# Eight places for the first two modulation vectors, and ten small transfers moved behind a later load

### What does this kernel compute?

```python
c_act = jax.nn.silu(c)
for l in range(DEPTH):
    mod = (c_act @ w_ada[l] + b_ada[l]).reshape(b, N_MOD, 1, D_MODEL)
    sh1, sc1, g1, sh2, sc2, g2, sh3, sc3, g3 = [mod[:, i] for i in range(N_MOD)]
    h = modulated_norm(x, norm_g[l, 0], sh1, sc1)
    x = x + 0.5 * g1 * swiglu(h, ffn_wg[l, 0], ffn_wu[l, 0], ffn_wd[l, 0])
    h = modulated_norm(x, norm_g[l, 1], sh2, sc2)
    ...
def modulated_norm(x, g, shift, scale):
    return rmsnorm(x, g) * (1 + scale) + shift
def swiglu(h, wg, wu, wd):
    return (jax.nn.silu(h @ wg) * (h @ wu)) @ wd
```

### What was edited?

The eight quarters of the first two vectors get a place each (`first_ada`), in tiles that are unused at that time. Their loads carry no wait; two are issued ahead of the 17 small row transfers, and the up weights go ahead of the last quarter. Only 256 columns of the constants are loaded at the start. The other columns, the pooling and router weights, their biases and a gain (ten transfers) are issued behind the load of the mixer's unit 2, and TensorE and VectorE wait for them right behind `ffn0`, GpSimd ahead of the pooling. TensorE multiplies ten products of zeros ahead of each of quarters 1 to 3 of the second vector and sixteen behind its turn. Two semaphores of the router become one.

```diff
@@ build
+        first_ada = [ada_raw[:, 0, :], ada_raw[:, 1, :], plain_over("mhi"), plain_over("mlo"), first_w[GATE][3],
+                     plain_over("hidhi0"), split_area["whi2"], split_area["wlo2"]]
...
-        waste = plain_over("hidhi0"), ar(4096, 2048)
+        waste = first_ada[5], ar(4096, 2048)
...
+        first_ada_landed = [sem("first_ada_landed23"), sem("first_ada_landed45")] + [sem(f"first_ada_landed{i}") for i in (6, 7)]
+        landed_with = [(ada_landed[0], 16), (ada_landed[1], 16), (first_ada_landed[0], 32), (first_ada_landed[0], 32),
+                       (first_ada_landed[1], 32), (first_ada_landed[1], 32), (first_ada_landed[2], 16), (first_ada_landed[3], 16)]
@@ SyncE
-            small(xin, a["x"][0].rearrange("(t p) d -> p t d", p=P), "x_landed")
-            small(cst[:, :], const_dram[:, 0:late_at], "const_landed")
+            small(xin, a["x"][0].rearrange("(t p) d -> p t d", p=P), "start_landed")
+            small(cst[:, 0:2 * P], const_dram[:, 0:2 * P], "start_landed")
+
+            def first_ada_loads(lo, hi):
+                for i in range(lo, hi):
+                    v, r = divmod(i, 4)
+                    sp.dma_start(first_ada[i].rearrange("p (k n) -> p k n", k=2),
+                                 a["w_ada"][0][r * 256:(r + 1) * 256, v * D:(v + 1) * D].rearrange("(k p) n -> p k n", p=P)
+                                 ).then_inc(landed_with[i][0], 16)
+
+            first_ada_loads(0, 2)
             sp.wait_ge(sem("rows_cleared"), 1)
...
-            for v in range(2):
-                vector_loads(v, (0, 1))
-                load(v, 0, kxn((a["ffn_wg"], a["ffn_wu"])[v][0, 0], 0, CH))
-                vector_loads(v, (2, 3))
+            first_ada_loads(2, 4)
+            load(0, 0, kxn(a["ffn_wg"][0, 0], 0, CH))
+            first_ada_loads(4, 7)
+            load(1, 0, kxn(a["ffn_wu"][0, 0], 0, CH))
+            first_ada_loads(7, 8)
             load(2, 0, a["ffn_wd"][0, 0][0:CH, :].rearrange("(k p) n -> p k n", p=P))
-            small(poolw[:, :, :], a["pool_w"][0].rearrange("g c d -> c g d"))
...
             for u in range(12):
                 load_unit("mix0", u)
+                if u == 2:
+                    small(cst[:, 2 * P:late_at], const_dram[:, 2 * P:late_at], "small_landed")
+                    small(poolw[:, :, :], a["pool_w"][0].rearrange("g c d -> c g d"))
+                    small(wrout[:, :, 0:NG], a["w_router_group_2"][0].rearrange("(k p) g -> p k g", p=P))
+                    for g in range(NG):
+                        small(wrout[:, :, NG + EG * g:NG + EG * g + EG],
+                              a["w_router_expert_2"][0, g].rearrange("(k p) e -> p k e", p=P))
+                    small(brout[:, 0:NG], a["b_router_group_2"].to_broadcast([P, NG]))
+                    small(brout[:, NG:NG + NE], a["b_router_expert_2"].rearrange("l g e -> l (g e)").to_broadcast([P, NE]))
+                    small(gdeal[:, :], a["ffn_norm_2"][0].rearrange("(p k) -> p k", p=P))
@@ GpSimd
-            wait("const_landed", 16)
+            wait("start_landed", 32)
...
             wait("pool_in_ready", 2)
+            wait("small_landed", 16 * 10)
@@ TensorE
-            wait("x_landed", 16)
-            wait("const_landed", 16)
+            wait("start_landed", 32)
...
             def ada_quarter(r, n, v_before=None):
                 i = r % 2
-                pe.wait_ge(ada_landed[i], (n + 1) * 16)
+                first_vectors = isinstance(v_before, int) and v_before < 2
+                if first_vectors:
+                    rows_ = first_ada[4 * v_before + r]
+                    pe.wait_ge(*landed_with[4 * v_before + r])
+                else:
+                    rows_ = ada_raw[:, i, :]
+                    pe.wait_ge(ada_landed[i], (n - 2) * 16)
...
+            wait("zeros_ready")
             wait("cact_ready")
             ada_half(0, 0)
             pe.wait_ge(sem("lam_exp"), 1)
             first_norm_sums()
             ada_half(0, 1)
             ada_turn(0)
-            ada_vector(1)
+            for r in range(4):
+                if r:
+                    keep_clock(10)
+                ada_quarter(r, 2 + r // 2, 1)
             ada_turn(1)
+            keep_clock(16)
...
-            wait("zeros_ready")
             chunked("ffn0", 2)
+            wait("small_landed", 16 * 10)
@@ VectorE
-                    dve.wait_ge(ada_landed[i], v * 32 + (16 * (r // 2) + 16))
+                    dve.wait_ge(ada_landed[i], (v - 2) * 32 + (16 * (r // 2) + 32))
...
             chunked("ffn0", 2)
+            wait("small_landed", 16 * 10)
             add_output("ffn0", mod(0, 2), half=True, vectors=3)
             norm(ng(0, 1), mod(0, 3), mod(0, 4), vectors=5)
```

More of the change, by code:

```diff
@@ L510, in vector_loads @@
                     ada_load(v // NMOD, v % NMOD, r, 2 * v + r // 2)
-            for v in range(2):
-                vector_loads(v, (0, 1))
-                load(v, 0, kxn((a["ffn_wg"], a["ffn_wu"])[v][0, 0], 0, CH))
-                vector_loads(v, (2, 3))
-            load(2, 0, a["ffn_wd"][0, 0][0:CH, :].rearrange("(k p) n -> p k n", p=P))
-            small(poolw[:, :, :], a["pool_w"][0].rearrange("g c d -> c g d"))
[L519 to L525, removed]
+            first_ada_loads(2, 4)
[3 more added lines that the diff above has]
+            first_ada_loads(7, 8)
+            load(2, 0, a["ffn_wd"][0, 0][0:CH, :].rearrange("(k p) n -> p k n", p=P))
             def dense(stage, layer, j, ada):
@@ L846, in ada_quarter @@
                         mm = pe.matmul(ps[32 * j:32 * j + 32, 6, 0:T], cact[:, k:k + 1].to_broadcast([P, 32]),
-                                       ada_raw[:, i, kk * D + j * T:kk * D + (j + 1) * T],
+                                       rows_[:, kk * D + j * T:kk * D + (j + 1) * T],
                                        start=(k == 0), stop=(k == KT - 1))
@@ L1118, in _ @@
             wait("pooled")
-            wait("small_landed", 16 * 9)
+            pass
             for j, b in enumerate((0, 6)):
@@ L1899, in _ @@
             expert_silu(0)
-            wait("router_max")
+            wait("router_exp_in")
             act.activation(rt[:, 64:72], rt[:, 56:64], ACT.Exp).then_inc(sem("router_exp"), 1)
-            wait("router_two")
+            wait("router_exp_in")
             act.activation(rt[:, 130:132], rt[:, 128:130], ACT.Exp).then_inc(sem("router_exp"), 1)
@@ L2480, in _ @@
             first_best(gl, gbest, gcand, ghot, c_("rank")[:, 8 - NG:8], NG)
-            dve.tensor_tensor(r_(56, NG), gl, spread(gbest, NG), ALU.subtract).then_inc(sem("router_max"), 1)
+            dve.tensor_tensor(r_(56, NG), gl, spread(gbest, NG), ALU.subtract).then_inc(sem("router_exp_in"), 1)
             link(dve.tensor_scalar(gcand, ghot, 1.0, -MASKED_OUT, ALU.subtract, ALU.mult))
@@ L2489, in _ @@
             first_best(rest, best2, cand, hot2, c_("rank_all"), NE)
-            dve.tensor_tensor(r_(128, 1), best2, best1, ALU.subtract).then_inc(sem("router_two"), 1)
+            dve.tensor_tensor(r_(128, 1), best2, best1, ALU.subtract).then_inc(sem("router_exp_in"), 1)
             dve.tensor_tensor(sel, hot1, hot2, ALU.add).then_inc(sem("router_sel"), 1)
```

### Where does the old version spend its time?

The page is one execution under the profiler, slowest core; times in us unless marked ns, Lnnn a source line. Parts: engine busy times, 40 slices in busy tenths (PEclk is TensorE's granted clock), DMA queues, the critical chain, the costliest instruction groups (busy, mean ns, idle before and its releaser), DMA issues.

```text
span 1529.0 us, 26895 instructions
## 1 busy us (share of the span) xinstructions
PE 1420.3 (93%) x11529; PEld 1272.5 (83%) x11529; DVE 898.7 (59%) x1043; ACT 620.7 (41%) x739; POOL 19.2 (1%) x24
## 2 busy tenths in 40 slices
PE   5999999999999999999999999999998989985666
PEld 3899998988999989999999899999997989752324
DVE  2687776648777778777766554556657644310002
ACT  2443445545444454444443444345444543310002
POOL 0000000400000000000000000000000000000000
PEclk8899999999999999999999999999999999998769
DMA  9888884516888759788554365553634349799996
GB/s 325 278 319 302 305 305 165 185 56 223 326 301 301 278 178 318 280 304 308 179 184 147 111 219 185 174 192 120 193 108 148 111 166 403 309 421 422 421 421 261
DMA packets 203911, 380.33 MB, mean 249 GB/s; under 512 B 12725, under 2 KB 158010, under 8 KB 192058
## 3 DMA queue, kind: packets, MB, share of 16 engines
q1 hardware_dynamic: 203834, 379.22, 68.6%
HBM read 378.14 MB, written 1.05 MB: 248 GB/s over the span
## 4 chain that ended last, share of the span: by engine, by line
PE 80%; DMA 10%; DVE 5%; ACT 4%; issue 1%; SPq 0%; DVEq 0%; ACTq 0%
PE ps L678 17%; PE ps L680 16%; PE ps L679 16%; PE ps L706 11%; DMA ada_raw<-in_w_exp_up_dram 7%; PE ps L707 5%; PE ps L1400 3%; ACT whi L1540 2%; DVE wlo L1964 2%; DMA ada_raw<-in_w_ada_dram 1%; PE ps L1383 1%; PE ps L846 1%; PE ps L793 1%; PE ps L1427 1%; DMA raw<-in_ffn_wd_dram 1%
## 5 line engine op out<-in xcount | busy, mean ns | idle before, releaser
L1964 DVE TENSOR_TENSOR wlo<-raw,whi 128x2048 fp32r<-128x2048 f32 (+1 forms) x188 | 425.5, 2263 | 240.6 <-ACT whi L1540 240.5
L1540 ACT ACTIVATE whi<-raw 128x2048 fp32r<-128x2048 f32 (+1 forms) x188 | 354.6, 1886 | 173.8 <-PE ps L680 146.7
L678 PE MATMUL ps<-h_both,whi 128*128 128x256 f32 x1320 | 379.9, 288 | 1.1 <-DVE wlo L1964 0.9
L679 PE MATMUL ps<-h_both,whi 128*128 128x256 f32 x1320 | 373.8, 283 | 0.0
L680 PE MATMUL ps<-h_both,wlo 128*128 128x256 f32 x1320 | 373.8, 283 | 0.0
L678 PEld LDWEIGHTS ps<-h_both,whi 128*128 128x128 f32 x1320 | 251.7, 191 | 8.9 <-issue 4.1
L706 PE MATMUL ps<-h_both,whi 128*128 128x512 f32 x704 | 254.9, 404 | 2.1 <-DVE h_both L1974 2.1
L679 PEld LDWEIGHTS ps<-h_both,whi 128*128 128x128 f32 x1320 | 251.8, 191 | 0.7 <-issue 0.5
L680 PEld LDWEIGHTS ps<-h_both,wlo 128*128 128x128 f32 x1320 | 251.7, 191 | 0.0
L678 PE MATMUL ps<-hidhi,whi 128*128 128x256 f32 x704 | 201.2, 286 | 2.1 <-DVE wlo L2101 2.1
L680 PE MATMUL ps<-hidhi,wlo 128*128 128x256 f32 x704 | 199.3, 283 | 0.0
(11 more groups left out here) (325 smaller groups left out, 1864.1 us busy)
## 6 DMA issues: line engine op xcount, KB each, us to landing
ada_raw<-in_w_ada_dram SPq DMA_DIRECT2D x72, 1024.0 KB, 5.2
raw<-in_ffn_wg_dram SPq DMA_DIRECT2D x44, 1024.0 KB, 6.2
raw<-in_ffn_wu_dram SPq DMA_DIRECT2D x44, 1024.0 KB, 5.3
raw<-in_ffn_wd_dram SPq DMA_DIRECT2D x44, 1024.0 KB, 6.6
raw<-in_w_in_dram SPq DMA_DIRECT2D x18, 1024.0 KB, 5.1
raw<-in_w_exp_down_dram SPq DMA_DIRECT2D x14, 1024.0 KB, 19.0
plain_whi<-in_w_exp_gate_dram SPq DMA_DIRECT2D x14, 1024.0 KB, 18.7
plain_wlo<-in_w_exp_gate_dram SPq DMA_DIRECT2D x14, 1024.0 KB, 16.3
```

The lines of the kernel that those rows point to most:

```text
L678: pe.matmul(o, wh, xh, start=start, stop=False, skip_group_check=shared)
L679: pe.matmul(o, wh, xl, start=False, stop=False, skip_group_check=shared)
L1540: act.activation(whi[s][:, 0:width], raw[s][:, 0:width], ACT.Copy).then_inc(high[s], 1)
L1964: dve.tensor_tensor(wlo[s][:, 0:width], raw[s][:, 0:width], whi[s][:, 0:width].bitcast(F32), ALU.subtract).then_inc(split[s], 1)
```

### How fast was the old version?

| what | value |
|---|---|
| median of the timed runs | 1530.58 us |
| the profiled execution: time, span | 1530.79 us, 1529.0 us |
| TensorE busy, share of the span | 1420.3 us, 93% |
| VectorE busy | 898.7 us, 59% |
| ScalarE busy | 620.7 us, 41% |
| moved by DMA | 380.33 MB, mean 249 GB/s |
| chain that ended last | PE 80%, DMA 10%, DVE 5%, ACT 4%, issue 1% |

### What was expected?

TensorE was taken to wait at the start for modulation quarters through two buffers, later busy almost without a gap. 1530.6 - 5 (start) + 13 (late small transfers) = 1538.6 us; predicted 1538.5 us, range 1533.5 to 1544.

### Did it help?

Slower: a run takes 0.71% more time than it did.

The changed kernel took 1542.83 us, the median of 5 runs (1538.05 to 1543.63), against 1530.57 us of the kernel before in the same rounds (1527.97 to 1531.8). The ratio is 1.0071, with a 95% interval of 1.006 to 1.0082: slower, by 12.3 us between the medians and by 10.9 us (9.2 to 12.6) by the ratio. The profiled execution took 1543.03 us, with a span of 1541.2 us.

The account below looks back on a forecast made before the run.

Parts of the forecast that it names:

- the late transfers cost 13 us of delay: End of the first feed-forward: VectorE and TensorE need all ten small transfers before the output's addition; 13 us, 8 if router transfers issue faster.
- complete 14.5 us after the addition could begin: End of the first feed-forward: the ten small transfers complete near 254 us, 14.5 us late; the addition began at 239.37 us before.
- 1.4 us returned by a faster addition: Output's addition after the first feed-forward: no longer waits for products, eight operations of 0.44 us instead of 4.9 us, returning 1.4 us.
- The four router transfers: SyncE's queue behind mixer unit 2's load: taken to hold it 8.28 us, the six other small transfers adding 3 us.
- the start gains 5 us: Start of the kernel: gaps between modulation quarters vanish and first products run at full clock; gain 5 us, at most 9.
- the beginning of the second vector: Start: hangs on the norm and VectorE's split after the first vector's modulation, not on transfers; stays near 28.6 us.
- four quarters and the thirty zero products between them fill about 10 us: Second vector on TensorE: quarters at up to 1.94 us each plus zeros; the last ends near 39 instead of 42.4 us.

### Why was the prediction right, and where its terms were off?

**The main cause.** The change makes VectorE and TensorE wait, right behind the first feed-forward, for ten small transfers that SyncE can issue only when the last down weights have been split, because they stand behind a load that waits for that split. VectorE stood still for 13.26 us, and the transfer that released it was the last of the ten. With these transfers issued at the start and all else as changed, the kernel took 1527.38 us, not 1542.83. With them issued as late as in the change, but the two waits put where the data is used, it took 1528.02 us. And moved alone, in the kernel before, they took it from 1530.82 to 1545.5 us. The loss takes both, transfers issued late and a wait ahead of their first use; with either put right it is gone.

**That the late transfers cost 13 us of delay** was right, and near in size: 14.1 us by the ratio of 1.0092 (11.5 to 16.7) when they were moved alone. The prediction had them complete 14.5 us after the addition could begin and 1.4 us returned by a faster addition. In the kernel before with the transfers moved alone, they were complete at 253.0 us, where the prediction had 254. In the changed kernel the wait was 13.26 us, the addition took 3.23 us for its eight operations instead of 4.9, and the idle TensorE lost its clock: the norm's small products and zeros ran at a granted clock of 0.50 (1.2 GHz), where it had been 1.00 (2.4 GHz), which took back 1.6 us (against the kernel before, the changed one was 7.1 us late at the addition's end and 8.7 us at the norm's first tile). From the modulation vector to the norm's first tile it went from 4.5 us ahead to 8.7 us late, 13.2 us in all. The four router transfers, which the prediction took at the 8.28 us of the start, held the queue for 6.82 us.

**That the start gains 5 us** was somewhat too high. The measured gain of the start alone is 3.7 us by the ratio of 0.9976 (2.1 to 5.2 us by its interval), and 2.4 us (0.9984) in the kernel with the waits put later. In single profiled executions, at the end of the first feed-forward, it was 4.5 us in the changed kernel, 2.1 us with the small transfers at the start and 2.5 us with the waits later. The step that was mis-sized is the beginning of the second vector, taken to depend on no transfer and to stay near 28.6 us: it was 29.82 us in the changed kernel and 31.73 us in the kernel with the small transfers at the start. Issued behind two quarters of 1 MB, the row transfers released TensorE only at 14.3 us, after 4.7 us of idle time; before, it went on to them at 11.5 us without a gap. Its granted clock fell (0.66 in the stretch from 10 to 20 us, 1.00 before), and the norm's sums took 3.7 us in one execution and 4.8 in another, against 4.6 before. With the rows put first again, the kernel took 1527.85 us, no less than without (ratios 0.9981 and 0.9976). Its profiled execution was 4.2 us ahead at the end of the first feed-forward and 1.0 us at the end, so the order buys time at the start that did not reach the end; why is open.

**That four quarters and the thirty zero products between them fill about 10 us** was right as an account (29.82 to 39.6 us: 5.0 us of quarters, 5.2 us of zeros, which overlap a little), though the prediction gave no price for the zeros and took them as harmless. They cost about as much as the start gained: without them and the sixteen behind them, 46 in all, the kernel with the small transfers at the start took 1523.12 us instead of 1527.38 (3.1 us by the ratios), and the second vector's rows were copied at 37.70 instead of 42.22 us. The waits that they were to fill are gone once every quarter has its own place; real products then follow each other, and the clock comes back with them alone, as early as with the zeros: in the one profiled execution of each kernel it rose between 36 and 37 us (1.93, 1.96, 1.83 and 1.05 us for the sixteen products of each quarter without zeros). The Trainium skill says on its page "TensorE: Matmul & The Clock Gate", section "What's actually happening", that the array is throttled by default and activity releases it; by that rule real products serve as well as zeros, and this trace agrees, with those four durations. The start of the program differs from the default that the page states: TensorE's first products, at 8.09 us in the kernel before, ran at a granted clock of 1.00 with nothing ahead of them.

**The sum.** 5 us of gain and 13 of loss gave 1538.6 us, a net loss of 8 us. Measured were 3.7 us of gain and 14.1 us of loss when each part ran alone, and 10.9 us of net loss together by the ratio (12.3 us between the medians, which put the kernel 4.3 us above the forecast). Both terms erred in the same direction, so nothing in the forecast was saved by errors that cancel. One part of the miss was not foreseen: in the profiled execution the changed kernel is 8.7 us late behind the norm and 11.8 us at 322 us of the kernel before, in the mixer's attention. There the granted clock shows 0.71 between 311 and 315 us and 0.65 between 331 and 335 us. The kernels without the long wait lost between 1.1 and 2.6 us in the same stretch, so a part of this belongs to any shift of the work. What decides it is left open.

### What carries over to other kernels?

A transfer that nobody needs soon may be issued late, but then its wait has to move with it, to the first instruction that reads the data; a wait for a whole group right behind a stage makes the next stage's beginning hang on the last member and on everything that stands ahead of it in the issuing queue. Before a wait is filled with idle products, look at whether the same change has already removed the wait: here the clock came back as early with four real quarters in a row, and the zeros between and behind them cost 3 to 4 us. And test the parts of a change one by one: this one held a gain of about 7 us (1530.82 to 1523.12 us, ratio 0.9956) that its own other parts hid.

### What did the hardware show that was not expected?

The same issue in SyncE's queue did not take the same time twice. The four router transfers of 32 KB each held the queue 6.82 us at the end of the feed-forward (8.28 us at the start of the kernel before), and 11.40 us when they stood behind the 1 MB transfers of the start. It goes with how far the transfers ahead had got: the router's 16 KB transfer issued just ahead of the four landed 7.4, 7.7 and 11.6 us after its issue in these three. The mean DMA share during the four does not order them (0.98, 0.86 and 0.88). SyncE's queue with the small transfers at the start:

```profile
9.56 0.46 SPq L469 DMA_DIRECT2D raw<-in_ffn_wg_dram  x1
10.06 4.79 SPq L422 DMA_DIRECT2D plain_exps<-in_w_ada_dram  x1
14.90 0.47 SPq L422 DMA_DIRECT2D plain_hidhi<-in_w_ada_dram  x1
...
18.24 7.87 SPq L422 DMA_DIRECT2D plain_wlo<-in_w_ada_dram  x1
26.16 0.80 SPq L469 DMA_DIRECT2D raw<-in_ffn_wd_dram  x1
...
30.14 11.40 SPq L413 DMA_DIRECT2D wrout<-in_w_router_expert_dram  x4
```

The same shows in 1 MB loads that carry no wait at all: 0.46 and 0.47 us for two, 4.79 and 7.87 us for others, in a stretch in which the DMA share is between 1.01 and 1.06. So loads without a wait did not leave SyncE free here. That the queue takes no more once enough is outstanding would fit these times, but no run tests it. The Trainium skill, "Perfetto Trace Analysis", section "Optimizing DMA Performance", reads a solid row of slices on the issuing sequencer as the generation of descriptors; in these traces the same four transfers took between 6.82 and 11.40 us, so more than their own number of pieces sets the length of their slices.

Nor does the queue's time follow the bytes: a 32 KB router transfer took 1.7 us of the queue (6.82 us for four), the 1 MB load of a mixer unit ahead of it 0.37 us.
